# Router logits with the router weights stationary, and the first group's rows made in two halves

## What was changed

The router logits are made transposed: `w_gr` (36 columns) is stationary, and the 384 tokens of a slice move, one matmul after each chunk, all eight summed in one bank. The shift logits are made in step 2 (eight matmuls of two columns), copied by DVE to `shT`, broadcast by two matmuls in step 3 and joined with the biases in `lgb`. ACT copies the finished logits (`lgT`), and three transposes bring them to token rows. The square sums go to two places, POOL's partial sum in step 6 and the last square in step 7, and DVE adds them before the root. The shift rows are made in halves before and after the ranks. The ranks are three matmuls over all 12 columns, with two groups of zero columns ahead of `og`; the group totals (L1829 before) move to the expert totals. The first gather is done by halves, with the expert mask's marks and rank between, and the first group's rows are scaled and split by halves. On DVE the weights of the experts are computed between these and the odd copies. POOL clears `sel_eT`, `y_hi`, `y_lo` only after the selection, and a short memset frees the last six weight slots ahead.

```diff
@@ POOL
+            pool.memset(og_all[:, 0:2, :], 0.0)
...
-            pool.memset(sel_eT[:].rearrange("p a n -> p (a n)").bitcast(F32), 0.0).then_inc(m_done, RING_M - 6)
+            pool.memset(fin[:], 0.0).then_inc(m_done, RING_M - 6)
+            pool.wait_ge(sel_ready, NT)
+            pool.memset(sel_eT[:].rearrange("p a n -> p (a n)").bitcast(F32), 0.0)
@@ ACT
-            act.wait_ge(ssq_step, KT - 1)
-            act.activation(rt[:, 0, 40:43], ps[:, 3, S_COL:S_COL + 2 * NT:2], ACT.Sqrt, bias=eps_t[:, 0:1], scale=1.0 / D)\
-                .then_inc(std_ready, 1)
+            act.wait_ge(logits, 3)
+            act.activation(lgT[:], ps[0:GROUPS + NE, 0, 0:N], ACT.Copy).then_inc(lg_out, 1)
+            act.wait_ge(lg_part, 3)
+            act.activation(rt[:, 0, 40:43], rt[:, 0, 36:39], ACT.Sqrt, bias=eps_t[:, 0:1], scale=1.0 / D).then_inc(std_ready, 1)
...
-            hg_high(0)
+            hg_high_first(0)
+            hg_high_first(1)
@@ DVE
             split_to(PRE_CH)
...
+            dve.wait_ge(ssq_step, KT - 1)
+            link(dve.tensor_copy(rt[:, 0, 36:39], ps[:, 3, S_COL:S_COL + 2 * NT:2]))
+            dve.tensor_tensor(rt[:, 0, 36:39], rt[:, 0, 36:39], ps[:, 3, S_COL + 8:S_COL + 8 + 2 * NT:2], ALU.add).then_inc(lg_part, 1)
...
+            def hg_scaled_first(half):
+                dve.wait_ge(gathered, half + 1)
+                dve.wait_ge(seg_shift, 1)
+                d = slice(512 * half, 512 * half + 512)
+                dve.scalar_tensor_tensor(out=hg[:, d], in0=ps[:, 6 - half, :], scalar=cmb[:, C_R:C_R + 1], in1=hg[:, d],
+                                         op0=ALU.mult, op1=ALU.add).then_inc(hg_full, 1)
@@ DVE, from the finished mask
+            hg_scaled_first(0)
+            hg_low_first(0)
+            dve.wait_ge(comb_ready, 1)
+            select_e(0, 3)
+            hg_scaled_first(1)
             dve.wait_ge(grp_exp, 1)
             link(dve.tensor_reduce(rt[:, :, 12:13], rt[:, :, 8:12], axis=AX, op=ALU.add))
             dve.wait_ge(exp2, 1)
             link(dve.tensor_scalar(rt[:, :, 22:23], rt[:, :, 21:22], 1.0, None, ALU.add))
+            hg_low_first(1)
+            xp_copy(0, 1)
...
-            dve.wait_ge(comb_ready, 1)
-            link_item = link
-            select_e(0, 3)
-            hg_scaled(0, 5)
-            hg_low(0)
+            xp_copy(0, 5)
...
-            for k in range(1, KT, 2):
-                xp_copy(0, k)
+            xp_copy(0, 7)
@@ PE, x1_sums
-                        for q in range(KT):
-                            ins = pe.matmul(ps[:, 2, 36 * which:36 * which + 36],
-                                            modT[:, 24 + q, which:which + 1].to_broadcast([P, P]), w_gr[:, q, :],
-                                            start=q == 0, stop=q == KT - 1)
...
-                    for t in range(NT):
-                        for q in range(6):
-                            ins = pe.matmul(ps[:, 0, 36 * t:36 * t + 36], xs[:, q, P * t:P * t + P], w_gr[:, q, :],
-                                            start=q == 0, stop=q == 5)
...
+                ins = pe.matmul(ps[0:GROUPS + NE, 0, 0:N], w_gr[:, k, :], xs[:, k, :], start=k == 0, stop=k == KT - 1)
+                if k == 2:
+                    for q in range(KT):
+                        ins = pe.matmul(ps[0:GROUPS + NE, 4, 0:2], w_gr[:, q, :], modT[:, 24 + q, :], start=q == 0, stop=q == KT - 1)
+                    ins.then_inc(logits, 1)
+                if k == 3:
+                    pe.wait_ge(lg_part, 1)
+                    for which in range(2):
+                        ins = pe.matmul(ps[:, 7, 36 * which:36 * which + 36], shT[:, which:which + 1].to_broadcast([GROUPS + NE, P]),
+                                        ident[0:GROUPS + NE, 0:GROUPS + NE], start=True, stop=True)
+                    ins.then_inc(logits, 1)
+                if k == 4:
+                    pe.wait_ge(lg_part, 2)
+                if k >= KT - 2:
                     pe.wait_ge(ht_ready, NT)
...
-                        c = S_COL + 2 * t
-                        pe.matmul(ps[:, 3, c:c + 2], sqsum[:, P * t:P * t + P], ones[:, 0:2], start=True, stop=False)
-                        ins = pe.matmul(ps[:, 3, c:c + 2], sq[:, (KT - 1) % 2, P * t:P * t + P], ones[:, 0:2], start=False, stop=True)
-                    ins.then_inc(ssq_step, 1)
+                        c = S_COL + 2 * t + 8 * (k == KT - 1)
+                        x = slice(P * t, P * t + P)
+                        ins = pe.matmul(ps[:, 3, c:c + 2], sqsum[:, x] if k == KT - 2 else sq[:, (KT - 1) % 2, x], ones[:, 0:2],
+                                        start=True, stop=True)
@@ PE, ranks
-            for t in range(NT):
-                for q in range(t):
-                    pe.matmul(ps[:, 2, 256 + 4 * t:260 + 4 * t], ones[:], og[:, q, :], start=q == 0, stop=False)
-                pe.matmul(ps[:, 2, 256 + 4 * t:260 + 4 * t], tri[:], og[:, t, :], start=t == 0, stop=True)
-            for t in range(NT):
-                ins = pe.matmul(ps[:, 3, 272:276], ones[:], og[:, t, :], start=t == 0, stop=t == NT - 1)
-            ins.then_inc(ranks, 1)
+            pe.matmul(ps[:, 2, 128:140], tri[:], og[:].rearrange("p t g -> p (t g)"), start=True, stop=False)
+            pe.matmul(ps[:, 2, 128:140], ones[:], og_all[:, 1:1 + NT, :].rearrange("p t g -> p (t g)"), start=False, stop=False)
+            pe.matmul(ps[:, 2, 128:140], ones[:], og_all[:, 0:NT, :].rearrange("p t g -> p (t g)"), start=False, stop=True).then_inc(ranks, 1)
+            shift_rows(1)
@@ PE, first gather
-            gather(0, 5)
...
+            def gather_part(half, t):
+                d = slice(512 * half, 512 * half + 512)
+                pe.wait_ge(ht_ready, NT * half + t + 1)
+                pe.matmul(ps[:, 6 - half, :], sel[:, t, :], ht_hi[:, t, d], start=t == 0, stop=False)
+                return pe.matmul(ps[:, 6 - half, :], sel[:, t, :], ht_lo[:, t, d], start=False, stop=t == NT - 1)
...
+            for t in range(NT):
+                ins = gather_part(0, t)
+            ins.then_inc(gathered, 1)
+            pe.wait_ge(marks_out, 2)
             pe.wait_ge(comb_ready, 1)
-            pe.wait_ge(marks_out, 2)
             mark(C_MASK, C_R)
+            gather_part(1, 0)
             rank_e(0, 3)
+            for t in range(1, NT):
+                ins = gather_part(1, t)
+            ins.then_inc(gathered, 1)
             for k in range(KT):
                 pack(0, k)
             pe.wait_ge(comb_ready, 3)
             mark(0, C_MASK)
+            for t in range(NT):
+                pe.matmul(ps[:, 3, 272:276], ones[:], og[:, t, :], start=t == 0, stop=t == NT - 1)
```

More of the change, by code:

```diff
@@ L874, in hg_high, with hg_high_first @@
             def hg_high(nx):
-                act.wait_ge(hg_full, nx + 1)
+                act.wait_ge(hg_full, nx + 2)
                 act.activation(hg_hi[:], hg[:], ACT.Copy).then_inc(hg_hi_ready, 1)
+            def hg_high_first(half):
+                act.wait_ge(hg_full, half + 1)
+                d = slice(512 * half, 512 * half + 512)
+                act.activation(hg_hi[:, d], hg[:, d], ACT.Copy).then_inc(hg_hi_ready, 1)
             def mark_copy(n, a, b):
@@ L1836, in gather @@
                     for t in range(NT):
-                        if isinstance(nx, int) and nx == 0 and half == 1:
-                            pe.wait_ge(ht_ready, NT + t + 1)
                         pe.matmul(ps[:, bank + half, :], sel[:, t, :], ht_hi[:, t, d], start=t == 0, stop=False)
```

92 lines of the change are left out of this document (54 added, 38 removed).

## What the kernel has to compute

```python
h2 = rms_norm(x, norm2_g) * (1 + mod[:, 4]) + mod[:, 3]
gp = softmax(hf @ w_group + b_group)              # 4 groups
g_top, g_idx = lax.top_k(gp, 1)                   # one group for each token
el = (hf @ w_router + b_router).reshape(n, 4, 8)
ep = softmax(el of the chosen group)
e_top, e_idx = lax.top_k(ep, 2)                   # two of its 8 experts
wts = g_top * e_top / sum(e_top)
hid = silu(hf @ w1[e]) * (hf @ w3[e])             # 256 hidden columns
out = sum over e of wts * (hid @ w2[e])
x = x + mod[:, 5] * out                           # then a final RMSNorm
```

## Where the time went without the edit

| | us |
|---|---|
| median of 3 runs | 688.17 (687.73 to 688.24) |
| the profiled execution | 690.18 |
| its span | 688.2 |
| PE busy | 624.2 (91%) |
| DVE busy | 321.5 (47%) |
| ACT busy | 213.2 (31%) |
| POOL busy | 21.9 (3%) |

### One profiled run, no edit

The page is one execution under the profiler, slowest core; times in us unless marked ns, Lnnn a source line. Parts: engine busy times, 40 slices in busy tenths (PEclk is TensorE's granted clock), DMA queues, the critical chain, the costliest instruction groups (busy, mean ns, idle before and its releaser), DMA issues.

```text
span 688.2 us, 9411 instructions
## 1 busy us (share of the span) xinstructions
PE 624.2 (91%) x3578; PEld 445.7 (65%) x3578; DVE 321.5 (47%) x680; ACT 213.2 (31%) x415; POOL 21.9 (3%) x33
## 2 busy tenths in 40 slices
PE   2898999978899999999999969999999999997864
PEld 1676878866899999899999844444344444442223
DVE  1652266975666666365652453323432433341125
ACT  4531333214445455234430321222122221211122
POOL 0000006000000000000022000000000000000000
PEclk9989999999999999999997689999999999999986
DMA  9996779978006505531067708999999999999902
GB/s 302 340 316 201 250 267 300 295 210 235 25 1 171 145 1 142 165 128 57 1 215 244 275 30 313 379 354 367 366 378 355 367 367 378 354 366 367 380 36 91
DMA packets 152542, 164.09 MB, mean 238 GB/s; under 512 B 10404, under 2 KB 140856, under 8 KB 152504
## 3 DMA queue, kind: packets, MB, share of 16 engines
q1 hardware_dynamic: 147560, 161.18, 71.5%
q10 hardware_dynamic: 4944, 2.39, 1.3%
HBM read 161.46 MB, written 2.10 MB: 238 GB/s over the span
## 4 chain that ended last, share of the span: by engine, by line
PE 80%; DMA 8%; DVE 5%; ACT 3%; issue 2%; SPq 2%; ACTq 0%; DVEq 0%
PE ps L1920 15%; PE ps L1483 12%; PE ps L1484 11%; PE ps L1485 11%; PE ps L1943 7%; PE ps L1520 3%; DMA raw<-w 3%; DMA feat_w<-dft_feat 2%; SPq L571 1%; DMA raw_h<-w 1%; PE ps L1891 1%; PE ps L1901 1%; PE ps L1892 1%; DMA x_tok<-x_sample 1%; PE ps L1839 1%
## 5 line engine op out<-in xcount | busy, mean ns | idle before, releaser
L1483 PE MATMUL ps<-h_hi,w_hi 128*128 128x384 f32 x288 | 100.9, 350 | 5.1 <-ACT sq L814 4.7
L1484 PE MATMUL ps<-h_lo,w_hi 128*128 128x384 f32 x288 | 97.3, 338 | 0.0
L1485 PE MATMUL ps<-h_hi,w_lo 128*128 128x384 f32 x288 | 97.2, 338 | 0.0
L520 DVE TENSOR_TENSOR w_lo<-raw,w_hi 128x1024 fp32r<-128x1024 f32 (+1 forms) x66 | 73.4, 1125 | 33.3 <-ACT w_hi L510 32.6
L1920 PE MATMUL ps<-raw,xp 128*64 128x512 f32 x320 | 74.9, 610 | 4.2 <-DMA raw<-w 3.8
L510 ACT ACTIVATE w_hi<-raw 128x1024 fp32r<-128x1024 f32 (+1 forms) x66 | 61.4, 947 | 18.8 <-DMA raw<-w_in 17.6
L1483 PEld LDWEIGHTS ps<-h_hi,w_hi 128*128 128x128 f32 x288 | 54.6, 190 | 11.7 <-issue 9.6
L1484 PEld LDWEIGHTS ps<-h_lo,w_hi 128*128 128x128 f32 x288 | 54.6, 190 | 0.6 <-issue 0.5
L1485 PEld LDWEIGHTS ps<-h_hi,w_lo 128*128 128x128 f32 x288 | 54.6, 189 | 0.0
L1920 PEld LDWEIGHTS ps<-raw,xp 128*64 128x64 f32 x320 | 22.2, 139 | 44.6 <-issue 43.8
L1943 PE MATMUL ps<-raw_o,hdT 128*64 128x512 f32 x96 | 44.3, 605 | 0.0
(11 more groups left out here) (321 smaller groups left out, 1114.6 us busy)
## 6 DMA issues: line engine op xcount, KB each, us to landing
raw<-w SPq DMA_DIRECT2D x80, 512.0 KB, 8.8
raw<-w_mod SPq DMA_DIRECT2D x24, 1024.0 KB, 8.8
raw_m<-w SPq DMA_DIRECT2D x32, 512.0 KB, 8.5
raw<-w_in SPq DMA_DIRECT2D x28, 512.0 KB, 6.6
raw_o<-w SPq DMA_DIRECT2D x12, 1024.0 KB, 10.9
raw_g<-w SPq DMA_DIRECT2D x8, 1024.0 KB, 9.7
raw<-w SPq DMA_DIRECT2D x8, 1024.0 KB, 9.9
raw<-w_in SPq DMA_DIRECT2D x7, 1024.0 KB, 9.0
```

The costliest lines, as they stand in the source:

```text
L520: eng.tensor_tensor(cut_chunk(w_lo, kind, i % SPLIT), raw_chunk(kind, s % RING, part), cut_chunk(w_hi, kind, i % SPLIT).bitcast(F32), ALU. ...
L1483: pe.matmul(out, a_hi, b_hi, start=start, stop=False)
L1484: pe.matmul(out, a_hi, b_lo, start=False, stop=False)
L1485: return pe.matmul(out, a_lo, b_hi, start=False, stop=stop)
```

## A guess before measuring

The chain of waits from the last output chunk to the first item's up projection was taken to gate the weight stream. That start moves from 410.44 to 398.2 us, so 688.17 - 12.2 = 676.0 us; 8-in-10 range 673.2 to 679.3.

## On the chip

The kernel now needs 1.6% less time.

The changed kernel takes 677.53 us (median of 4 runs, 676.19 to 680.02), the one before 688.2 us in the same measurement (4 runs, 687.73 to 690.24). The ratio is 0.9844, with a 95% interval of 0.9808 to 0.9879, so 10.7 us less, where 12.2 were forecast. The profiled execution took 677.06 us, its span 675.3.

A forecast was written before the change was run, and what follows sets the result against it.

The forecast's parts named there:

- the 3.7 us wait: Between gather and packs: PE's wait for whole rows, 3.68 us from 398.93 to 402.61, was to go.
- POOL's clearing: Moved behind the selection, beside DVE's mask chain: taken to cost nothing, up to 1.5 us if it slowed DVE.
- the mask's marks: Sign in the gather: PE waits under 1 us ahead of them, as the expert mask ends last by 0.4 us.
- clock of 0.50: Sign on PE's clock: the half level past 400 us would show the forecast wrong.
- the last chunk's end: Last output projection chunk: to end at 371.35 us, 0.2 us earlier (0.9 earlier to 0.8 later).
- Router matmuls between the chunks: One fp32 matmul of 384 columns on 36 stationary ones after each output chunk, taken at 0.67 us each.
- rival 5: Narrow stationary doesn't help: 2.2 us per 384-column matmul eats the gain, a third more leaves 10.5; chance 0.02.
- the cheap end of the forecast's bracket: Eight narrow step 2 matmuls: 0.5 us if cost goes by columns loaded, 1.9 the dear end, 0.9 taken.
- From the last marks to the first up step: After the packs: marks 0.57, group totals 0.64, expert totals 0.69, scatter 1.0 us.
- rival 2: Clock stays low into the first item: gain 5.3 us, time 682.9, with half of it 679; chance 0.14.
- rival 1: Clock returns sooner, 2.4 GHz through marks and gather: gain 14.5 us, time 673.7; chance 0.14.
- Rivals 3 and 4: 3: weight stream sets the end, no gain, 688, chance 0.03; 4: clock lost in the items, slower, chance 0.01.

The follow-up runs named there:

- r8: Changed kernel with only two of the eight router matmuls and two of the eight narrow ones, 75% of the router sum left out: 671.82 us, ratio 0.9774.
- r9: r5 with the router matmuls of chunks 0 to 5 issued two and two, the last two as they were: 675.14 us, ratio 0.9819.
- r5: Changed kernel with its three group-total matmuls issued behind packs 3, 4 and 5 instead of before the expert totals: 676.32 us, ratio 0.9825.
- r3: Kernel before plus only the gather and the first group's rows by halves and DVE's new order: 685.49 us, ratio 0.9957.
- r7: Changed kernel with four more matmuls that nobody reads in PE's wait for the one-hot: 677.62 us, ratio 0.9837.
- r10: r5 with eleven matmuls that nobody reads in PE's waits (three before the one-hot, three before the selection, five before the mask): 674.93 us, ratio 0.983.
- r12: r9 and r10 together: group totals among the packs, router matmuls two and two, eleven unread matmuls in PE's waits: 674.1 us, ratio 0.9803.
- r1: The changed kernel measured again, nothing altered: 677.8 us, ratio 0.9839.
- r4: Changed kernel with the old rank step, six rank matmuls and three group totals ahead of the selection: 679.32 us, ratio 0.9869.
- r11: r5 measured once more in the set of r9 and r10: 676.48 us, ratio 0.9822.
- r6: Changed kernel with POOL's clearing of sel_eT at its old place, without the wait for the selection: 677.97 us, ratio 0.9847.

## Review

### Why the prediction was right, and where its sum was off

The mechanism was right, and part of the agreement was luck. The first item's start set everything behind it: from the end of the first up steps to the end of the span were 272.2 to 275.7 us in all fourteen traces (274.24 before, 273.15 changed), with that point anywhere between 28.3 and 42.6 us behind the last chunk. What sets the length of that rest is partly the weight stream, which the forecast took only to follow: from 410 us to 640 the DMA share of the changed kernel is 1.06 to 1.08, and from 600 to 640 PE is busy for 31.8 of the 40 us and waits for weights. So the moment that counts is the one at which the first steps free their slots. That the stretch from the first item on came out equal, 277.71 us for 277.76, is chance: its first 4.62 us were 1.0 us longer than before, and the rest 1.1 us shorter. The steps behind the last chunk came as forecast up to the mask, within 0.5 us each. The rows by halves took the 3.7 us wait away, DVE became what the last packs wait for (0.23 to 0.29 us at a time), and POOL's clearing cost nothing. PE waited 0.31 us ahead of the mask's marks (under 1 was the sign), and no clock of 0.50 stood past 400 us. One sign failed: the last chunk's end was to be 0.9 us earlier to 0.8 later, and counted from the first chunk's start it came 1.2 us later than before. Where the sum was off:

1. *Router matmuls between the chunks: 0.67 us taken, 0.92 measured* (r8, r9). A matmul's own cost was taken right (0.64). Missing was a price for each place at which fp32 matmuls interrupt the one-pass stream, 0.28 us. At 0.25 us too little each, the six in the stretch make 1.5 us. The eight narrow matmuls cost 1.70 - 1.17 = 0.53 us instead of 0.9 (-0.4), the two broadcasts 0.56 instead of 0.43 (+0.1). Together +1.2 us of the 1.4 by which the chunks missed (42.1 for 40.7). This is rival 5 in part: at a third more than taken it put the gain at 10.5 us, and 0.92 is 37% more than 0.67.

   The chain has the eight narrow matmuls, and the source view gives their records (ns min/median/max):

```profile
347.51 0.53 PE ps L1808 x16
...
L1803 PEld LDWEIGHTS ps<-xs,w_gr x16: 109/112/114, 335.8 to 371.5; 128*36 128x36 f32 x16
L1803 PE MATMUL ps<-xs,w_gr x16: 486/500/515, 335.8 to 371.8; 128*36 128x384 f32 x16
...
L1808 PEld LDWEIGHTS ps<-modT,w_gr x16: 113/120/120, 347.0 to 347.8; 128*36 128x36 f32 x16
```

   Sixteen records in 0.53 us are 33 ns each, and the 32 of line 1772 with full loads took 3.72 us, 116 ns each. So the price went by the columns loaded, the cheap end of the forecast's bracket. The load records themselves last 112 and 120 ns, so they overlap: the spacing, not the record's length, is the price. The Trainium skill's rule for weight loads (TensorE: Matmul & The Clock Gate, section LDWEIGHTS) gave an estimate of 0.5 us for the eight, from 30 ns a load. The trace agrees (0.53 us, 33 ns).

2. *From the last marks to the first up step: 2.9 us taken.* At full clock it is 3.1: 0.69 + 0.67 + 1.10 in r5's rows (marks, expert totals, scatter) and the group totals' 0.65. In the changed trace it is 3.75 (393.84 to 397.59), since the clock fell within it.
3. *The clock, taken as one level for each step.* It was right on average only. The packs started 18.24 and 16.86 us after the last chunk in two traces of one program, around the forecast's 17.6, and the first up steps ended at 32.69 and 29.23, around 30.4. Part of rival 2 was in the first trace (the first up steps lost 1.0 us of the 3.6), part of rival 1 in the second. That one level for each step met the average of the runs was luck: the forecast gave no reason for it.

With +1.4 and +0.2 us the sum would have been 10.6 us, and the two measurements of the changed kernel gave 10.7 and 11.2. The touched stretch in its two traces (8.65 and 12.12 us less) is too scattered to test that closer. Rivals 3 and 4 fell, since the stream followed the start and the item stage kept its length at a clock of 1.00. Rival 5 fell as a whole, since a router matmul would have had to cost 2.2 us.

### What to carry over

In this kernel, work put in small pieces between the steps of a dense stream paid for each place, not only for each instruction (0.28 us, beside 0.64 us of matmul). Putting the pieces two and two, where nothing waits for them, won 0.61 us over the chunks. Where a long chain of small steps gates a rigid stage, it paid to halve the block that is handed over (packs 5.0 us sooner, the first item 4.2, in r3) and to put work that isn't on the chain into waits (all of its 0.65 us, in r5). Compare such changes by stretches between landmarks, since unchanged parts of this kernel moved by 6 us between traces, over half of the gain.

### What was not expected of the hardware

- With four idle-filling matmuls the clock fell 9.9 us behind the last chunk, without them 6.1 to 7.1, and nothing was saved (r7). Eleven kept it at 2.4 GHz in both profiled runs that had them (r10, r12). In the eight other traces of the changed kernel and its variants with all router matmuls the time at half clock in this stretch was 6.8 us (r1, r5), 13.6 (r4, r7, r9, r11) or 17.1 (changed, r6). Where it falls matters as much as how long it is: 6.8 us cost nearly nothing when they were over by the packs.
- An fp32 matmul of 384 columns in two records of 500 ns takes 0.77 us from start to start alone and 0.71 in a pair, on 36 stationary columns, whose load record is 112 ns against 190 for 128.
- In this kernel stretches between the same landmarks repeat within 0.01 us where the clock is steady: the eight chunks took 42.09 or 42.10 us in nine traces.
